# Layer 1's prompt attention with keys on partitions and split products

### What does this kernel compute?

```python
def fox_prompt(h, w_in, b_f, w_o):
    q, k, v, logf = fox_project(h, w_in, b_f)
    c = jnp.cumsum(logf, axis=1)
    ...  # fox_attend for each block of 128 queries
    return o @ w_o, k, v, logf

def fox_attend(q, cq, qpos, k, v, ck, kpos):
    logits = jnp.einsum('bqkgd,bskd->bkgqs', qg, k.astype(f32)) * (HEAD_DIM ** -0.5)
    logits = logits + (cq_ - ck_)
    causal = kpos[None, :] <= qpos[:, None]
    p = jax.nn.softmax(jnp.where(causal, logits, -jnp.inf), axis=-1)
    o = jnp.einsum('bkgqs,bskd->bqkgd', p.astype(v.dtype), v)
```

### Which lines change?

Layer 1 gets attention functions of its own; layer 0's stay. They are written out, with no hardware loop.

- Logits are formed with keys on partitions: one step is 128 keys by 128 queries of four heads, 512 columns, with 10 such steps for each key-value head. A step's probabilities go into the value product as they are, so that neither they nor the outputs are turned.
- Every product is split: queries and keys are kept as high halves (`qa`, `ka`), stacked with the low halves on partitions, in fp32r. A score step is two matmuls (three on the diagonal, where the mask is added by a product with the identity), a value step three. The value tile has a block of ones beside the values, so that the row sums come out of the same product.
- The maxima need the other orientation, so a separate pair of fp32r matmuls for each head and query block forms logits only for VectorE's row maximum. Four maxima are turned together (`pe_top`), written to 32 rows of `qb` (`dve_rows`), and enter the scores through the contraction.
- ScalarE takes the exponential of 512 columns and copies it once more as the high half; VectorE subtracts for the low half. VectorE also forms the low half of the queries, and normalizes by a reciprocal of 512 columns.
- GpSimd prepares constant rows ahead of layer 1's head (`pool_rows`) in place of loading `hsel`, and places queries and keys.

```diff
+        MAXES = {2: ((0, 3, (0, 1)),), 3: ((0, 3, (2, 3)),), 7: ((1, 0, (0, 1, 2, 3)),), 8: ((1, 1, (0, 1, 2, 3)),), 9: ((1, 2, (0, 1, 2, 3)),)}
+        TURNS = {0: ((0, 2),), 4: ((0, 3),), 8: ((1, 0),), 9: ((1, 1),)}
+        NEXT_Q = {0: (0, 1, 2), 1: (3, 4, 5), 2: (6, 7), 3: (8, 9, 10), 4: (11, 12, 13), 5: (14, 15)}
+        def pe_maxes(pe, g, qt, heads):
...
+                if h == 0 and s:
+                    pe.wait_ge(*since("a1_rows", s))
+                if n >= 2:
+                    pe.wait_ge(*since("a1_md", n - 1))
+                q = slice(qt * P, qt * P + P)
+                pe.matmul(ps[:, h % 2, 0:w], qa[:, h, q], ka[:, g, 0:w], start=True, stop=False)
+                pe.matmul(ps[:, h % 2, 0:w], qb[0:96, h, q], kb_[0:96, g, 0:w], start=False, stop=True).then_inc(S1("a1_mx"), 1)
+        def pe_scores(pe, i):
...
+            pe.matmul(out, ka[:, g, k], qa[:, :, q], start=True, stop=False)
+            ins = pe.matmul(out, kb_[:, g, k], qb[:, :, q], start=False, stop=(kb < qt))
+            if kb == qt:
+                ins = pe.matmul(out, identR[:, :], causR[:, :].unsqueeze(1).to_broadcast([P, GR, P]), start=False, stop=True)
+        def pe_values(pe, i):
...
+            pe.matmul(out, values(0, kb, g), ph[:, i % 2, :], start=(kb == 0), stop=False)
+            pe.matmul(out, values(1, kb, g), ph[:, i % 2, :], start=False, stop=False)
+            pe.matmul(out, values(0, kb, g), pl[:, i % 2, :], start=False, stop=(kb == qt)).then_inc(S1("a1_o"), 1)
+        def pe_attn1(pe):
+            for n in range(16):
+                pe_qpanel(pe, 0, n)
...
+            for qt in range(3):
+                pe_maxes(pe, 0, qt, range(GR))
+                if qt < 2:
+                    pe_top(pe, 0, qt)
+            for i in range(NKV * NP + 2):
+                g, j = i // NP, i % NP
+                if i >= 2:
+                    pe_values(pe, i - 2)
...
+                pe_scores(pe, i)
+                for up, qt in TURNS.get(j, ()):
+                    if g + up < NKV:
+                        pe_top(pe, g + up, qt)
+                for up, qt, heads in MAXES.get(j, ()):
+                    if g + up < NKV:
+                        pe_maxes(pe, g + up, qt, heads)
+                if g + 1 < NKV:
+                    for n in NEXT_Q.get(j, ()):
+                        pe_qpanel(pe, g + 1, n)
...
+        def act_attn1(act):
...
+                act.activation(prob[:, i % 2, :], ps[:, 2 + i % 2, :], ACT.Exp, scale=SCALE).then_inc(S1("a1_p"), 1)
+                act.wait_ge(*since("a1_p", i + 1))
+                act.activation(ph[:, i % 2, :], prob[:, i % 2, :], ACT.Copy).then_inc(S1("a1_ph"), 1)
...
+        def dve_maxes(dve, g, qt, heads):
...
+                dve.tensor_tensor_reduce(junk[:, 0:w], ps[:, h % 2, 0:w], const[:, K_CAU + SEQ - w:K_CAU + SEQ], SCALE, -3e38,
+                                         ALU.add, ALU.max, mxr[:, s % 2, h:h + 1]).then_inc(S1("a1_md"), 1)
...
+        def low_half(eng, i):
...
+            eng.tensor_tensor(pl[:, i % 2, :], prob[:, i % 2, :], ph[:, i % 2, :].bitcast(F32), ALU.subtract).then_inc(S1(low_sem(i)), 1)
...
+        def pool_rows(pool):
+            in_turn(pool, pool.tensor_copy(qb[HD:96, :, :], const[HD:96, K_HS:K_HS + GR].unsqueeze(2).to_broadcast([32, GR, SEQ])))
+            in_turn(pool, pool.memset(kb_[96:P, :, :].bitcast(F32), 0.0))
...
```

More of the change, by code:

```diff
@@ L66 @@
 K_UPP = K_LOW + 1
-K_HG = K_UPP + 1
-K_ROT = K_HG + NKV
+K_HS = K_UPP + 1
+K_GS = K_HS + GR
+K_HI = K_GS + NKV
+K_LO = K_HI + 1
+K_ROT = K_LO + 1
 K_COS = K_ROT + 128
@@ L286, in build @@
         biasS, maskS = scs[:, 0:PAST], scs[:, PAST:PAST + 1]
-        work0 = at[0]
+        raws = [part(3 * TOK, 0).rearrange("p (b t) -> p b t", b=3)]
+        vnews = [part(PC, FRONT - 2 * PC)]
+        knews = [part(PC)]
+        for k, l1 in enumerate((vnews, knews)):
+            l1.append(const[:, K_COS + k * PC:K_COS + k * PC + PC])
         raw = part(3 * TOK, work0).rearrange("p (b t) -> p b t", b=3)
+        raws.insert(0, raw)
         fm = part(3 * TOK).rearrange("p (b t) -> p b t", b=3)
@@ L322, in build @@
         ssm = part(16)
+        assert at[0] <= FRONT - 2 * PC
+        PH0 = 4 * GR * SEQ + 2 * QT * 3 * P
+        ktoks = [ktok, part(QT * PC, PH0).rearrange("p (t c) -> p t c", t=QT)]
+        prob = part(2 * SEQ).rearrange("p (b c) -> p b c", b=2)
+        top = topr.bitcast(F32)
+        assert at[0] + 4 * P == FRONT
+        junk = rt[:, 0:SEQ]
+        vsplit = vp.rearrange("p (x t a b d) -> p x t a b d", x=2, t=QT, a=2, b=3)
+        Vt5 = Vt.rearrange("p t (a b d) -> p t a b d", a=2, b=2)
+        rinv = const[:, K_SIN:K_SIN + SEQ]
+        mxr = small[:, 32:40].rearrange("p (b h) -> p b h", b=2)
+        mxc = small[:, 40:44]
+        nmx = small[:, 44:48]
         otflat = OT.rearrange("p k t -> p (k t)")
@@ L831, in act_cum @@
             act.wait_ge(S("gate_pe"), 4)
-            for g in range(NKV):
-                act.activation(kaug[HD:HD + NH, g, 0:SEQ], ps[HD:HD + NH, 0, :], ACT.Copy, scale=const[HD:HD + NH, K_HG + g:K_HG + g + 1])
+            act.wait_ge(S("gate_dve"), 4)
+            act.activation(pl[HD:96, 0, :], ps[HD:96, 0, :], ACT.Copy, scale=-1.0 / SCALE).then_inc(S1("ck_hi"), 1)
+            act.wait_ge(*since("ck_hi", 1))
+            act.activation(prob[HD:96, 1, :], pl[HD:96, 0, :].bitcast(F32), ACT.Copy, scale=const[HD:96, K_HI:K_HI + 1]).then_inc(S1("ck_hi"), 1)
             act.wait_ge(S("gate_pe"), 3)
@@ L891, in pe_head @@
                         ins = pe.matmul(ps[0:rows, 4 + half, 0:HT], swap[0:rows, 0:rows],
-                                        raw[0:rows, u % 3, half * HT:half * HT + HT], start=True, stop=True)
+                                        raws[l][0:rows, u % 3, half * HT:half * HT + HT], start=True, stop=True)
                     ins.then_inc(S(f"{tag}_rot"), 1)
@@ L949, in act_head @@
                             act.wait_ge(S(f"{tag}_cp"), upto(copied, l, u))
-                    act.activation(v520(raw[0:rows, t % 3, :]), pair(t % 2, rows), ACT.Copy).then_inc(S(f"{tag}_raw"), 1)
+                    if l == 1 and t == 3:
+                        act.wait_ge(*since("k1_lo", 2))
+                    act.activation(v520(raws[l][0:rows, t % 3, :]), pair(t % 2, rows), ACT.Copy).then_inc(S(f"{tag}_raw"), 1)
                     if last_in(l, t) and ahead:
@@ L965, in act_head @@
             if l == 1:
-                keep(Vt, vnew, "v", 4, "stores")
+                keep(Vt, vnews[1], "v", 4, "stores")
+                for e in range(2):
+                    ins = act.activation(vsplit[:, 0, :, :, 2 * e, :], Vt5[:, :, :, e, :], ACT.Copy)
+                ins.then_inc(S1("v1_hi"), 1)
                 act.wait_ge(S("k_out"), 32)
@@ L983, in dve_head @@
                         split_low(dve, f"head{l}", 0, pn + 1, h, HK, head_cols(l, pn + 1))
+                if l == 1 and t < 2:
+                    dve.wait_ge(*since("k1_hi", t + 1))
+                    for half in range(2):
+                        lo, g = HD * half, 2 * t + half
+                        ins = dve.tensor_tensor(kb_[0:HD, g, :], raws[1][lo:lo + HD, t, 0:SEQ], ka[lo:lo + HD, g, :].bitcast(F32), ALU.subtract)
+                    ins.then_inc(S1("k1_lo"), 1)
                 if not rotates(l, t):
@@ L1026, in pool_head @@
                 src, kind = src_of(l, t), T[t][3]
-                if kind == "k":
+                if kind == "k" and l == 1:
+                    pool.wait_ge(S("gate_pe"), 1)
+                    for half in range(2):
+                        lo = HD * half
+                        ins = pool.tensor_copy(ka[lo:lo + HD, 2 * t + half, :], src[lo:lo + HD, 0:SEQ])
+                        if half == 0:
+                            in_turn(pool, ins)
+                    ins.then_inc(S1("k1_hi"), 1)
+                    pool.wait_ge(*since("k1_hi", t + 1))
+                    for half in range(2):
+                        lo = HD * half
+                        in_turn(pool, pool.tensor_copy(ka[HD - lo:P - lo, 2 * t + half, :], ka[lo:lo + HD, 2 * t + half, :].bitcast(F32)))
+                    ins = pool.tensor_copy(knT[:, t, :], src[:, SEQ:TOK])
+                elif kind == "k":
                     in_turn(pool, pool.tensor_copy(kaug[0:HD, 2 * t, :], src[0:HD, :]))
@@ L1535, in pool_attn @@
                 gather_rows(pool, late_keys(x).rearrange("p j c -> p (j c)"), K, 4 + x).then_inc(S(f"late_k{x}"), 16)
+        PAIRS = [(qt, kb) for qt in range(QT) for kb in range(qt + 1)]
+        NP = len(PAIRS)
+        FIRST = (0, 1, 3, 6)
+        MAXES = {2: ((0, 3, (0, 1)),), 3: ((0, 3, (2, 3)),), 7: ((1, 0, (0, 1, 2, 3)),), 8: ((1, 1, (0, 1, 2, 3)),), 9: ((1, 2, (0, 1, 2, 3)),)}
+        TURNS = {0: ((0, 2),), 4: ((0, 3),), 8: ((1, 0),), 9: ((1, 1),)}
+        NEXT_Q = {0: (0, 1, 2), 1: (3, 4, 5), 2: (6, 7), 3: (8, 9, 10), 4: (11, 12, 13), 5: (14, 15)}
@@ new lines, in build, with step_no, values, value_rows @@
```

(173 more changed lines are left out.)

148 lines of the change are left out of this document (116 added, 32 removed), and 4 rows, old and new, of the table LATER.

### Where does the old version spend its time?

How to read it: one execution, slowest core, us unless ns; L and a number is a source line. 1 busy time by engine, 2 the same in 40 slices (tenths; PEclk the granted TensorE clock), 3 DMA queues, 4 the chain that set the end, 5 groups by cost and what they waited for, 6 DMA issues and landing times.

```text
span 1727.8 us, 30862 instructions
## 1 busy us (share of the span) xinstructions
PE 1564.5 (91%) x12129; PEld 1403.1 (81%) x12129; DVE 791.7 (46%) x1723; ACT 666.3 (39%) x1191; POOL 206.8 (12%) x313
## 2 busy tenths in 40 slices
PE   6888888989798999999999778899697999998998
PEld 4874566776497999998899767787497999997998
DVE  1437877774345333334344534443335433344344
ACT  4524334443235333334333444445225333334224
POOL 0222311111111000000000421110212000000012
PEclk9899778898898999999999988899898999999999
DMA  9337620022523455454141130003721322222121
GB/s 292 110 126 244 195 98 25 0 110 101 206 97 100 146 170 170 142 174 158 54 132 55 39 125 25 24 29 122 264 91 57 98 84 86 97 85 78 39 97 50
DMA packets 154553, 189.79 MB, mean 110 GB/s; under 512 B 6806, under 2 KB 148414, under 8 KB 150167
## 3 DMA queue, kind: packets, MB, share of 16 engines
q1 hardware_dynamic: 144930, 147.90, 26.9%
q0 software_dynamic: 5600, 36.44, 5.7%
q10 hardware_dynamic: 3936, 4.24, 0.8%
HBM read 183.92 MB, written 4.83 MB: 109 GB/s over the span
## 4 chain that ended last, share of the span: by engine, by line
PE 72%; issue 9%; DVE 8%; ACT 4%; DMA 3%; POOL 2%; POOLq 0%; DVEq 0%; ACTq 0%; SPq 0%; PEldq 0%
PE ps L548 54%; PE ps L1328 2%; PE ps L574 2%; PE ps L1257 2%; PE ps L1310 2%; DMA ring<-in_w_ada 2%; PE ps L1278 1%; DVE arena L1491 1%; PE ps L1546 1%; PE ps L1319 1%; PE ps L585 1%; DVE arena L1483 1%; DVE arena L1473 1%; PE ps L647 1%; ACT arena L1395 1%
## 5 line engine op out<-in xcount | busy, mean ns | idle before, releaser
L548 PE MATMUL ps<-hH,wH 128*128 128x260 f32 x2608 | 537.3, 288 | 53.2 <-DVE hL L732 26.1
L548 PE MATMUL ps<-hH,wL 128*128 128x260 f32 x2608 | 532.3, 286 | 0.0
L548 PE MATMUL ps<-hL,wH 128*128 128x260 f32 x2608 | 531.7, 286 | 0.0
L548 PEld LDWEIGHTS ps<-hH,wH 128*128 128x128 f32 x2608 | 409.7, 192 | 61.6 <-issue 59.4
L532 DVE TENSOR_TENSOR wL<-ring,wH 128x1024 fp32r<-128x1024 f32 (+1 forms) x164 | 196.2, 1198 | 532.0 <-ACT wH L526 531.8
L526 ACT ACTIVATE wH<-ring 128x1024 fp32r<-128x1024 f32 (+1 forms) x182 | 188.5, 1037 | 572.2 <-PE ps L548 552.4
L548 PEld LDWEIGHTS ps<-hH,wL 128*128 128x128 f32 x2608 | 409.1, 192 | 0.0
L548 PEld LDWEIGHTS ps<-hL,wH 128*128 128x128 f32 x2608 | 408.7, 192 | 0.0
L1395 ACT ACTIVATE arena<-arena 128x128 f32<-128x128 f32 (+3 forms) x128 | 72.2, 564 | 186.3 <-DVE arena L1477 101.7
L1310 PE MATMUL ps<-arena 80*128 (+4 forms) x256 | 101.8, 489 | 7.7 <-DVE arena L1376 2.6
L1328 PE MATMUL ps<-arena 128*128 (+1 forms) x640 | 92.0, 278 | 13.8 <-ACT arena L1403 13.2
(11 more groups left out here) (297 smaller groups left out, 1827.0 us busy)
## 6 DMA issues: line engine op xcount, KB each, us to landing
ring<-in_w_ada SPq DMA_DIRECT2D x48, 1024.0 KB, 8.1
ring<-in_w_up SPq DMA_DIRECT2D x44, 1024.0 KB, 5.1
ring<-in_w_down SPq DMA_DIRECT2D x16, 1024.0 KB, 5.4
ring<-in_w_in_a SPq DMA_DIRECT2D x8, 1024.0 KB, 7.0
ring<-in_w_down SPq DMA_DIRECT2D x8, 768.0 KB, 4.6
ring<-in_w_in_b SPq DMA_DIRECT2D x6, 1024.0 KB, 5.3
ring<-in_w_o_a SPq DMA_DIRECT2D x4, 1024.0 KB, 10.1
ring<-in_w_o_b SPq DMA_DIRECT2D x4, 1024.0 KB, 10.0
```

The costliest lines, as they stand in the source:

```text
L548: ins = pe.matmul(ps[:, 2 * p + half, 0:HT], w[:, h, kc, t * P:t * P + P], mov[:, k0 + kc, half * HT:half * HT + HT], start=(first and kc ...
```

### How long did it take before?

| | us |
|---|---|
| median of 3 runs | 1725.12 (1725.08 to 1725.94) |
| span of the profiled execution | 1727.8 |
| TensorE busy in it | 1564.5 (91%) |
| VectorE busy | 791.7 (46%) |
| ScalarE busy | 666.3 (39%) |
| GpSimd busy | 206.8 (12%) |

### What did the forecast say?

It took the stage as bound by hand-overs between short units, with VectorE taking over after the change. Terms of 114 + 30 + 3 + 20 gave 167 us against 179; 10 us taken off gave 1715 us, range 1696 to 1738.

### What happened to the run time?

Run time went up by 2.9%.

The changed kernel took 1777.48 us (1774.23 to 1782.27, 4 runs) beside 1725.53 us for the kernel before on the same chip: a ratio of 1.0294, 95% interval 1.0271 to 1.0317, about 51 us slower. The forecast was 1715 us.

The account below looks back on a forecast made before the run.

Parts of the forecast that it names:

- Its sum for the stage: First query projection to sample attention: 114 + 30 + 3 + 20 = 167 us against 179.
- prologue: Front of the stage, hiding behind nothing: query halves 4 us, three query blocks of maxima with two turned chains 16 us.
- third, last and drain: End of the stage: about 38 us a group for three groups, 30 us for the last, 3 us to drain.
- the price of the reciprocals: VectorE in each head group: reciprocals and normalizing estimated together at 6 us.
- the overlap of VectorE's steps with TensorE's: Each head group: maxima steps are VectorE's, projection steps TensorE's, so they add in part: about 38 us.
- The starting point: Stage of 179 us before: no single engine fills it, 27% of the chain is issue, hand-overs between short units bind.
- about 30 us of TensorE a group: One head group: 24 score and 30 value matmuls 13 us, 32 narrower for maxima 5, next projection 12.
- the maxima's matmuls: TensorE in each head group: 32 narrower matmuls for the maxima, 5 us.
- 16 maxima: VectorE in each head group: 16 maxima with their hand-overs, 11 us.
- VectorE's 34 us: Each group: maxima 11, low halves 6, subtracted-maximum chains 5, rows 3, query low halves 3, reciprocals and normalizing 6 us.
- its way to slower: Idle TensorE lowers its clock, maxima hand-overs exposed: group 44 us, stage 190, kernel 1736; slower by over 0.2%: 0.32.
- GpSimd's new rows: GpSimd's constant rows: they about cancel the load that they replace.

### Why was the prediction wrong?

The forecast was 1715 us (1696 to 1738), faster; it measured 1777, slower. Its sum for the stage, from the end of the first query projection to the sample attention, was 167 us in place of 179. It measured 222. By parts, in us, from the chain of waits; the prologue is the query halves and the first maxima, ahead of the first group's steps, and a group ends where the next one's projection begins in the chain:

| | prologue | first group | second group | third, last and drain | stage |
|---|---|---|---|---|---|
| forecast | 20 | 38 | 38 | 71 | 167 |
| the change | 25.1 | 49.4 | 51.0 | 96.5 | 222.0 |
| with copies in place of the reciprocals | 25.2 | 45.4 | 47.5 | 80.7 | 198.9 |
| with maxima of 8 columns | 21.5 | 48.1 | 48.6 | 87.1 | 205.3 |
| without the maxima | 16.2 | 40.3 | 41.0 | 80.0 | 177.5 |
| copies, and no maxima | 16.2 | 39.2 | 39.2 | 67.2 | 161.8 |

Two steps of it failed: the price of the reciprocals, and the overlap of VectorE's steps with TensorE's.

**Main cause: reciprocals of 512 columns, and maxima as a step of their own, for both of which TensorE waits.** The 16 reciprocals cost 23.1 of the 43.0 us that the stage lost: with a copy in their place it took 198.9 us, and the kernel 1759 us, still 31 us over the kernel before. With the maxima left out and the reciprocals kept, the stage took 177.5 us and the kernel 1738. With both away it was 161.8 us, and the kernel 1721 us, beside 1728 for the kernel before in the same job. Of the 44.5 us that the maxima cost in the stage, 16.7 are shown to be VectorE's time, by the width of its passes; the rest is open between hand-overs and TensorE's matmuls.

**The starting point was misread.** The forecast took from the chain of waits that no engine fills the stage and that hand-overs bind it. But TensorE was busy 160.9 of its 179.0 us in the kernel before (ends of matmuls are modelled) and idle for 18.1. In the changed kernel it was busy 154.8 of 222.0 and idle for 67.2. The change thus took almost no work off TensorE and brought in the waits itself. The forecast counted about 30 us of TensorE a group; it was busy for 37.9 and 36.2 us in two stretches of 51 us (1090 to 1141 and 1141 to 1192). Of this the maxima's matmuls, forecast at 5 us a group, are 36.6 us in all, 9 a group: so much less TensorE was busy in the stage without them.

**The reciprocal was mis-sized by a factor of five.** The forecast gave four reciprocals with their normalizing products 6 us a group, as if each reciprocal cost a plain pass of about 0.6 us. The term measured 16.8 us a group ((53.7 + 13.5) / 4), since one reciprocal took 3.36 us for 64x512, beside 0.69 us for a copy of the same tile. The length goes with columns: before, the normalizing reciprocal had 4 columns and took 0.175 us, so one column costs (3357 - 175) / 508 = 6.3 ns. The new layout holds each sum 64 times over on partitions, which saves nothing, and has 512 columns where the old one had 4. The trace of the kernel before had the price, in another stage, and it was not looked up:

```profile
L684 DVE RECIPROCAL rt<-rt x4: 3391/3403/3403, 36.0 to 1304.6; 128x520 f32<-128x520 f32 x4
```

The Trainium skill bears on this in VectorE: DVE Perf Modes, "First, the fixed hardware budget", which says that a reciprocal runs on iterative divide operations with a repeat count of 8. The trace agrees that it is no plain pass, at 3357 / 691 = 4.9 times a copy. Of the 42.7 us that the 16 reciprocals cost over copies, 23.1 us were exposed, and 13 of these behind 1194 us, in the third group's end and the last group. Twelve of the sixteen lie in the chain of waits. One way in which they get there shows in it: VectorE forms the reciprocal (L1847) ahead of the 32 rows that carry the subtracted maxima into the scores (L1825), for which TensorE's next product (L1677) waits:

```profile
1093.89 3.37 DVE const L1847
1098.17 0.71 DVE qb L1825
1099.12 0.55 PE ps L1677
```

With copies TensorE waited 11.0 us in place of 19.0 for these rows, and 7.7 in place of 16.0 for the maxima to be turned. The same reciprocals in another place of VectorE's order were not tried.

**The maxima were right in VectorE's busy time and wrong in what they hide behind.** The forecast gave 16 maxima 11 us a group on VectorE; they measured 40.4 us for all 64, or 10.1. It then let VectorE's 34 us and TensorE's 30 overlap, to 38 us a group. Measured: 49.4 and 51.0 us. With copies in place of the reciprocals, which is the price that the forecast had, it was still 45.4 and 47.5, so the overlap failed by itself. Without the maxima it was 40.3 and 41.0, and the stage was 44.5 us shorter, more than their time on VectorE. With 8 columns in each pass and every hand-over kept, 20.8 us of passes bought 16.7 us. The other 28 us are hand-overs, TensorE's matmuls and the short instructions; no run here parts these three. That TensorE was busy 36.6 us less without the maxima, and idle only 8 us less, speaks for its matmuls as a large part, but this is not shown by itself. The kernel before made as many such passes (31.3 us of them), on logits that it needed anyway; the changed kernel makes them on logits that serve for the maxima alone, and forms the logits once more.

**A hand-over that the sum did not have.** Once a group the queries go from PSUM through ScalarE's copy, ScalarE's high halves and VectorE's low halves (GpSimd beside it) before TensorE can go on. The timeline of the changed kernel, 1083 to 1100 us (in brackets the idle time before and what ended it; L1766 forms the high halves, L1833 the low ones, L1891 GpSimd's copies, L1677 is the next group's first product for a maximum):

```profile
1084.81 0.59 ACT L1758 ACTIVATE sq<-ps 128x520 f32<-128x520 f32 x1
...
1085.42 1.71 ACT L1766 ACTIVATE qa<-sq 64x768 fp32r<-64x768 f32 x2
1086.30 2.45 DVE L1833 TENSOR_TENSOR qa<-sq,qa 64x768 fp32r<-64x768 f32 x2 [0.67 <-ACT qa L1766]
1086.73 2.71 POOL L1891 CAST qb<-qa 64x768 fp32r<-64x768 f32 x2 [34.09 <-ACT qa L1766]
...
1089.65 0.29 PEld L1677 LDWEIGHTS ps<-ka,qa 128*128 128x128 f32 x1 [4.47 <-issue]
1089.68 0.45 PE L1677 MATMUL ps<-ka,qa 128*128 128x128 f32 x1 [4.06 <-DVE qa L1833]
```

The weight loads that follow take 0.29 to 0.34 us in place of 0.19, at a lower granted clock. Busy time and granted clock of the stretches in, behind and before it (length, then busy time of PE, PEld, DVE, ACT and POOL, then the clock, share and rate of DMA):

```profile
1085.60:1089.60 4.00, 0.02 (x1) 0.00 (x0) 2.44 (x3) 2.73 (x4) 2.74 (x3) 0.71 0.01 2
1089.60:1096.00 6.40, 4.70 (x14) 3.54 (x14) 4.78 (x18) 1.71 (x3) 1.40 (x8) 0.50 0.00 0
...
1082.00:1085.60 3.60, 3.01 (x14) 1.90 (x13) 2.72 (x5) 2.21 (x5) 0.00 (x0) 1.00 0.00 0
```

TensorE was busy 3.0 of 3.6 us at 1.00 of its clock (2.4 GHz), idle for 4 us, and then had 0.50 (1.2 GHz) for the next 6.4 us; a 512-column matmul of the scores or values has a pitch of 0.43 us at that level and 0.23 us at the full one. The forecast named the lower clock as its way to slower and counted it out of the sum. What the clock alone costs was not isolated. With the reciprocal and the maxima gone a group still took 39.2 us, more than the 38 that were forecast with both, and TensorE still waited 4.9 us a group for the query halves.

**Ahead of the stage the loads did not cancel.** The forecast let GpSimd's new rows cancel the load that they replace. The first query projection began 12.2 us later (1022.3 in place of 1010.1). From the chain of the kernel before, the last fill ahead of this place, the load, and the first gather of cached log-forget values:

```profile
977.17 0.47 POOL arena L1008
...
978.16 4.30 DMA arena<-in_hsel
...
982.72 1.03 POOL ring L449
```

The same fill begins at 978.46 in the changed kernel, so 1.3 of the 12.2 us arose earlier, where traces of kernels that are equal up to there differ by up to 5 us. From behind the fills to the first gather the rows take 8.2 us (979.2 to 987.4), where the kernel before took 4.9: 3.4 us more. The gathers take 1.4 us less. From their end to the gate's first step on ScalarE it is 8.4 us in place of 1.2: here stands the splitting of the keys, copies on GpSimd from 999.2 to 1005.0 and a subtraction on VectorE of 1.0 us. Eight matmuls of the gate, with the same columns, took 3.43 us at a granted clock of 0.67 in place of 2.26 at 1.00, and the other 0.5 us lie around them. With the rows moved behind the head the projection began 7.1 us earlier, counted from that fill, and the stage kept its 222 us; together with the copy in place of the reciprocal the kernel took 1750 us, so the two savings add. That the key copies hold the rest is read from the chain and was not tried.

**What held.** A 512-column split matmul at full clock has a pitch of 0.23 us (0.25 was estimated), and VectorE's low half takes 0.69 us (0.6 was estimated). The forecast's own way to slower had its mechanism right in part (exposed hand-overs of the maxima, a lower clock), but with 190 us for the stage it was still 32 us short; it had the reciprocal as a plain pass too, which is 23 of them.

The 52.7 us between the two profiled spans, in all: 12.1 ahead of the stage, 43.0 in it, 2.4 back behind it. Shown by runs are 7.1 of the first (the rows) and 23.1 of the second (the reciprocals).

### What carries over to other kernels?

Before a reduction or a normalization changes its layout, price each new pass by operation and by columns from a row of the trace that has this operation, in whatever stage it stands: a reciprocal is not a copy, and replicated partitions do not make it cheaper. When work moves off TensorE, ask which queue carries what is left, in order, and add what lies between two TensorE steps at full length; here 83 us of VectorE's work, taken away with 128 matmuls, bought 60 us of the stage. A pass that rides on a product needed anyway is cheaper than the same pass on a product of its own, which the engine's busy time does not show. And work that one engine does early "in its idle time" counts when that engine's queue also issues the gathers that the next stage waits for: of 8.2 us of such rows 7.1 came back when they were moved.

### What did the runs show of the hardware?

- VectorE's reciprocal takes 6.3 ns a column between 4 and 512 columns (0.175 and 3.36 us), at 64 partitions from PSUM as at 128 from SBUF (3.40 us for 520 columns). A copy of 64x512 from PSUM takes 0.69 us.
- The masked maximum takes 0.29 us at 128 columns, 0.69 at 512 and 0.166 at 8, and each has 0.083 us for reading the accumulator behind it.
- After 4 us of waiting TensorE's granted clock stood at 0.50 for 6.4 us, with the engine busy 4.7 us of them.
